# Down projection by block products: the sums of the blocks on VectorE instead of Pool

**Profile.** The page is one execution under the profiler, slowest core; times in us unless marked ns, Lnnn a source line. Parts: engine busy times, 40 slices in busy tenths (PEclk is TensorE's granted clock), DMA queues, the critical chain, the costliest instruction groups (busy, mean ns, idle before and its releaser), DMA issues. The chain is left out here.

```text
span 3197.3 us, 47959 instructions
## 1 busy us (share of the span) xinstructions
PE 2928.6 (92%) x17652; PEld 2619.4 (82%) x17652; DVE 1697.6 (53%) x3044; ACT 1207.5 (38%) x2588; POOL 1187.1 (37%) x1364
## 2 busy tenths in 40 slices
PE   8999799979899999878899997997989999997787
PEld 6877688868899999756678886887879999996566
DVE  3223188865655555466642221887575555546565
ACT  4223277733322222323343232776242222223234
POOL 1000288834445444247400001332434544434562
PEclk9999899989999999989999998999999999999899
DMA  4799577644632221642327885776322222246233
GB/s 161 169 217 248 174 258 250 214 138 135 194 97 82 64 83 49 234 144 77 99 89 195 251 203 200 264 261 206 110 87 76 79 67 83 63 143 199 95 97 124
DMA packets 459831, 477.80 MB, mean 149 GB/s; under 512 B 38432, under 2 KB 351808, under 8 KB 455376
## 3 DMA queue, kind: packets, MB, share of 16 engines
q1 hardware_dynamic: 459600, 474.75, 48.4%
HBM read 322.60 MB, written 165.81 MB: 153 GB/s over the span
## 5 line engine op out<-in xcount | busy, mean ns | idle before, releaser
L213 PE MATMUL ffn_bank<-ffn_x,ffn_w 128*128 128x320 f32 (+1 forms) x2464 | 734.3, 298 | 17.4 <-DVE ffn_p L2214 6.2
L214 PE MATMUL ffn_bank<-ffn_x,ffn_w 128*128 128x320 f32 (+1 forms) x2464 | 732.2, 297 | 0.0
L215 PE MATMUL ffn_bank<-ffn_x,ffn_w 128*128 128x320 f32 (+1 forms) x2464 | 732.1, 297 | 0.0
L213 PEld LDWEIGHTS ffn_bank<-ffn_x,ffn_w 128*128 128x128 f32 x2464 | 470.3, 191 | 19.9 <-issue 14.0
L214 PEld LDWEIGHTS ffn_bank<-ffn_x,ffn_w 128*128 128x128 f32 x2464 | 470.7, 191 | 0.1
L215 PEld LDWEIGHTS ffn_bank<-ffn_x,ffn_w 128*128 128x128 f32 x2464 | 470.4, 191 | 0.0
L213 PE MATMUL ffn_bank<-ffn_dw,ffn_dx 128*128 128x512 f32 x704 | 293.5, 417 | 109.1 <-DVE ffn_dx L2242 100.5
L214 PE MATMUL ffn_bank<-ffn_dw,ffn_dx 128*128 128x512 f32 x704 | 286.7, 407 | 0.0
L215 PE MATMUL ffn_bank<-ffn_dw,ffn_dx 128*128 128x512 f32 x704 | 286.7, 407 | 0.0
L213 PEld LDWEIGHTS ffn_bank<-ffn_dw,ffn_dx 128*128 128x128 f32 x704 | 139.3, 198 | 167.0 <-issue 87.9
L1798 POOL TENSOR_TENSOR ffn_s<-ffn_s,ffn_p 128x256 f32<-128x256 f32 x88 | 74.8, 850 | 336.0 <-DVE ffn_p L2223 336.0
(11 more groups left out here) (281 smaller groups left out, 6731.9 us busy)
## 6 DMA issues: line engine op xcount, KB each, us to landing
ffn_dr<-in_w_down SPq DMA_DIRECT2D x198, 256.0 KB, 2.8
ffn_raw<-in_w_gate_up SPq DMA_DIRECT2D x88, 512.0 KB, 5.2
ffn_ar<-attn_turned SPq DMA_DIRECT2D x36, 512.0 KB, 5.4
fox_ks<-k_split SPq DMA_DIRECT2D x16, 1088.0 KB, 5.1
band_ks<-k_split SPq DMA_DIRECT2D x16, 1088.0 KB, 5.1
hidden<-ffn_s SPq DMA_DIRECT2D x44, 288.0 KB, 2.1
hidden<-ffn_u SPq DMA_DIRECT2D x44, 288.0 KB, 2.3
qkvw_raw<-in_w_a_in SPq DMA_DIRECT2D x5, 2048.0 KB, 9.6
```

The source lines that it names most:

```text
L213: pe.matmul(out, xh, wh, start=first, stop=False, skip_group_check=joined)
L214: pe.matmul(out, xh, wl, start=False, stop=False, skip_group_check=joined)
L215: return pe.matmul(out, xl, wh, start=False, stop=last, skip_group_check=joined)
```

**Starting point.**

| | before |
|---|---|
| median of the runs | 3189.1 us |
| the profiled execution's own time | 3199.06 us |
| its span | 3197.3 us |
| TensorE matmul busy | 2928.6 us (92%) |
| VectorE busy | 1697.6 us (53%) |
| Pool busy | 1187.1 us (37%) |
| first matmul of the down stage, idle before | 109.1 us in both blocks, 100.5 us ended by the hidden low part on VectorE |

**Task.**

```python
def swiglu(x, w_gate_up, w_down):
    gate, up = jnp.split(x @ w_gate_up, 2, axis=-1)
    return (jax.nn.silu(gate) * up) @ w_down

# in the loop over the layers, for the prompt and for the streams
h = h + swiglu(rms_norm(h, g_ffn[l]), w_gate_up[l], w_down[l])
```

**Change tried.** All sums of the down stage except `add_first` (product 1's additions to the residual rows) are issued by VectorE. They keep their waits. The loop of VectorE places them by step: the weight sum of step x+3 comes first, then the weight low part of step x+2 and the hidden low part of step x, then the sums of hidden blocks and of results.

```diff
-                for c in range(FC):
-                    third_x(c)
                 for n in range(12):
                     add_first(n)
-                for x in range(step(7, 0), step(3, 0)):
-                    p, c = product_of(x), x % FC
-                    if step(6, 0) <= x + 4 < step(3, 0):
-                        weight_sum(x + 4)
-                    if p == 7:
-                        second_x(c)
-                        if c < 7:
-                            first_x(c)
-                    if p == 6:
-                        if c < 4:
-                            first_x(7 + c)
-                        elif c < 8:
-                            take_seventh(c - 4)
-                    if p == 4 and 2 <= c < 6:
-                        add_both(c - 2)
-                    if step(4, 7) <= x < step(4, 7) + FC:
-                        fourth_x(x - step(4, 7))
...
+                def weight_sum(s):
+
+                    c, raw_ = s % FC, ws_raw[s % WS]
+                    dve.wait_ge(dw_in[s % WS], weight_loads(s))
+                    if product_of(s) == 5:
+                        ins = dve.tensor_tensor(out=raw_[:, 1, :], in0=raw_[:, 1, :], in1=raw_[:, 0, :], op=ALU.subtract)
+                    else:
+                        dve.wait_ge(dwl_ready, s - FC + 1)
+                        ins = dve.tensor_tensor(out=tsum[:, c, :], in0=tsum[:, c, :], in1=raw_[:, 1, :],
+                                                 op=ALU.add if product_of(s) == 6 else ALU.subtract)
+                    ins.then_inc(t_made, 1)
...
                 for x in range(2, STEPS):
-                    if product_of(min(x + 3, STEPS - 1)) == 7:
+                    p, c = product_of(x), x % FC
+                    ahead = product_of(min(x + 3, STEPS - 1))
+                    if ahead == 7:
                         third_weight((x + 3) % FC)
+                    elif ahead in (6, 4, 5):
+                        weight_sum(x + 3)
                     if x + 2 < STEPS:
                         weight_low(x + 2)
                     hidden_low(x)
                     if x == step(2, 0):
                         streams_out(0)
+                    if p == 2:
+                        third_x(c)
                     if x == step(7, 0):
                         streams_out(1)
-                    for p, after in ((2, 7), (4, 5)):
-                        if 0 <= x - step(after, 0) < 4:
-                            block_out(p, x - step(after, 0))
+                    if p == 7:
+                        if c < 4:
+                            block_out(2, c)
+                        second_x(c)
+                    if p == 6:
+                        if c < 4:
+                            take_seventh(c)
+                        else:
+                            first_x(c - 4)
+                    if p == 4:
+                        if c < 4:
+                            add_both(c)
+                        elif c < 8:
+                            first_x(3 + c)
+                        else:
+                            fourth_x(c - 8)
+                    if p == 5:
+                        if c < 4:
+                            block_out(4, c)
+                        else:
+                            fourth_x(c - 1)
+                        if c == 10:
+                            fourth_x(10)
```

More of the change, by code:

```diff
@@ L1846, in _ @@
                                 third_sum(f + 1)
[L1847 to L1881, removed]
                 def add_first(n):
@@ L2232, in third_weight, with third_x, second_x @@
                                       ).then_inc(t3_made, 1)
+                def third_x(c):
+                    dve.wait_ge(hx_in[group(XG, c)], 32)
+                    dve.wait_ge(hy_in[group(YG, c)], 16)
+                    low = hidden_part(c, 1)[:, 0:WC]
+                    dve.tensor_tensor(out=low, in0=hidden_part(c, 0)[:, 0:WC], in1=low, op=ALU.subtract
+                                       ).then_inc(s3_made, 1)
+                def second_x(c):
+                    dve.wait_ge(dxl_ready, step(7, c) + 1)
+                    dve.wait_ge(hy_in[group(YG, FC + c)], 16)
+                    low = hidden_part(c, 1)[:, 0:WC]
+                    dve.tensor_tensor(out=low, in0=hidden_part(FC + c, 1)[:, 0:WC], in1=low, op=ALU.subtract
+                                       ).then_inc(s2_made, 1)
@@ new lines, in first_x, with fourth_x @@
+                def first_x(c):
+                    dve.wait_ge(s2_made, c + 1)
+                    up = hidden_part(c, 0)[:, 0:WC]
+                    dve.tensor_tensor(out=up, in0=up, in1=hidden_part(c, 1)[:, 0:WC], op=ALU.add).then_inc(s1_made, 1)
+                def fourth_x(c):
+                    up = hidden_part(FC + c, 0)[:, 0:WC]
+                    dve.tensor_tensor(out=up, in0=up, in1=hidden_part(c, 1)[:, 0:WC], op=ALU.subtract
+                                       ).then_inc(s4_made, 1)
@@ new lines, in take_seventh, with add_both @@
+                def take_seventh(j):
+                    dve.wait_ge(m_kept, 4 + j + 1)
+                    dve.wait_ge(first_added, 12)
+                    dve.tensor_tensor(out=rows_of(UPPER[j], 1), in0=rows_of(UPPER[j], 1), in1=kept2[j][:],
+                                       op=ALU.subtract).then_inc(seventh_added, 1)
+                def add_both(j):
+                    dve.wait_ge(m_kept, 8 + j + 1)
+                    dve.tensor_tensor(out=rows_of(LOWER[j], 0), in0=rows_of(LOWER[j], 0), in1=kept2[j][:],
+                                       op=ALU.add).then_inc(both_added, 1)
```

**Effect.** The kernel now needs 1.4% more time.

With the change the kernel takes 3237.05 us (median of four runs, 3229.86 to 3243.18) against 3190.69 us before (four runs, 3186.13 to 3199.49). The ratio is 1.0136, 95% interval 1.0111 to 1.0162: slower by about 43 us by this ratio, by 46.4 us from median to median. The profiled execution of the changed kernel took 3229.86 us with a span of 3228.1 us, 30.8 us above the span of the kernel before. That execution is the fastest of the changed kernel, and the profiled one of the kernel before, at 3199.06 us, is slower than three of its four runs; so the traces show some two thirds of the 46.4 us.

What follows compares the result with a forecast made beforehand. VectorE's wait for weight loads was to bound down-projection steps: per block +5 us (products 6, 4), +8 us (product 5), about 5 us back (products 2, 7), net +8 us, +16 us in all; 3205 us, range 3155 to 3245.

Steps and rivals of the forecast that it cites:

- VectorE's total hardly grows, since its own work is no longer stretched: Both feed-forward blocks: 85 sums per block move to VectorE; without Pool beside it, a subtraction takes 0.69 us, not 1.75.
- 3.8 us each against 3.55: Down projection, products 6 and 4: waiting for the load in VectorE's order makes two steps take 7.6 us.
- +5 us: Products 6 and 4 of a block: the longer steps add this over their 22 steps.
- +8 us: Product 5, two blocks loaded: steps of 4.85 us against 4.0 add this over some nine steps; also the net per block.
- Less contention should give back about 5 us: Products 2 and 7 of a block: less contention between VectorE and Pool was to save this time.
- The way to the other side that the prediction named: Loads land in time; four VectorE operations bound steps at 2.8 us instead of 3.55, 33 per block; near 3143 us; faster 0.32.

**Why the prediction was right in direction and short in size.**

**The main cause is the place of the weight sums in VectorE's order.** They wait there for loads that are issued only two steps earlier, ahead of the low part that TensorE needs next. Putting only these 33 sums per block on VectorE and leaving all others on Pool made the kernel slower by 74 us (3264.03 against 3189.75 us). Leaving all sums on VectorE and moving only the weight sum behind the hidden low part brought the changed kernel from 3237.05 to 3150.3 us. The wait for the loads in products 6, 4 and 5 of the first block went from 61.1 to 10.1 us with that.

**"VectorE's total hardly grows, since its own work is no longer stretched": right.** VectorE's busy time rose by 8.6 us for 170 more operations. The hidden low part of 128x512 takes 0.68 us in products 6, 4 and 5 throughout. Beside Pool the same operation had taken 1.75 us at 1464.05 in the kernel before; it began 0.49 us after this sum of Pool:

```profile
1463.56 1.69 POOL L1879 TENSOR_TENSOR ffn_tsum<-ffn_tsum,ffn_dr 128x512 f32<-128x512 f32 x1
```

The Trainium skill, page SBUF — State Buffer, section Who interferes with whom, says that a VectorE instruction with two SBUF inputs contends with a GpSimd instruction (GpSimd is Pool here) that reads SBUF, and that the order of issue decides which of them has to wait. This case's traces agree that the two contend: 0.68 us alone, 1.75 us beside Pool, and 1.178 us on average for an addition once Pool had the weight sums back.

**"3.8 us each against 3.55" in products 6 and 4: right mechanism, too small.** The loop over two steps was put together as a load of 2.62 us, three VectorE operations of 2.07 us, matmuls of 2.73 us and 0.2 us of signals, 7.6 us in all. Measured, a step of product 6 takes 4.47 us (49.2 / 11) and one of product 4 takes 4.30 us, 8.6 to 8.9 us for two. The term that was mis-sized most is the step of 2.73 us, which holds for matmuls at a steady 0.23 us from one to the next. Of ten rounds in the first block five kept to that, with a first step of 2.82 to 2.89 us, and took 7.62 to 8.50 us, 8.0 on average; in the other five a run of the first step's matmuls came 0.43 us apart, the step took 4.16 to 4.41 us and the round 9.5 us on average. Over all ten the step means 3.59 us and the round 8.73. The load was longer too, but by less: from issue to the sum 2.56 to 3.39 us in six rounds of product 6, 2.84 us on average. VectorE's three operations took 1.9 us. The 0.2 us of signals was an estimate without a row; in one round 0.15 us passed from the hidden low part to the matmul and 0.09 us from the end of the step to the load. The two products cost 16.7 us in the first block and 17.2 us in the second, where +5 us was said.

**"+8 us" in product 5: too large.** It cost 3.9 us in the first block (47.0 to 50.9 us) and 6.4 us in the second (44.4 to 50.8 us). The step was said to be 4.85 us against 4.0 before. It is 4.63 and 4.62 us, and before it was 4.27 and 4.04 us; the 4.0 was read from a window that also held steps of product 3.

**"Less contention should give back about 5 us" in products 2 and 7: half right.** It gave 6.7 us in the second block (1.5 in product 2, 5.2 in product 7). In the first it gave nothing (0.9 us less in product 2, 1.4 us more in product 7). VectorE stands before a load of two blocks in product 7 too, a wait that the kernel before already had, and the two blocks differ in the clock: with the change product 7 had a granted clock of 0.87 in the first block and 1.00 in the second, before 0.86 in both. In the last steps of product 7 the first weight sums for product 6 wait as well, 6.7 us in the first block and 4.8 us in the second. Why the time came back in the second block alone is left open.

**The sum.** For one block +8 us was forecast, +16 us in all; the whole stage of seven products measured +20.3 us in the first block (321.8 to 342.1) and +15.9 us in the second (317.9 to 333.8). Over both blocks products 6 and 4 cost 33.9 us where 10 was said, product 5 cost 10.3 where 16 was said, and products 2 and 7 gave back 6.2 where 10 was said, so the errors partly cancel. Outside the two stages the profiled execution was 5 us shorter. From median to median the kernel lost 46.4 us, about three times the forecast; that 3237.05 us lies within 3155 to 3245 is owed to the width of the range and not to the sum.

**The way to the other side that the prediction named existed, but not in this order of operations.** It said that if the loads landed in time, steps bound by four VectorE operations, 2.8 us instead of 3.55, would bring 3143 us (0.75 us over 66 steps give 3140). With the weight sum one place later, behind the hidden low part, the loop runs over three steps, a step of product 6 takes 2.93 us, and the kernel takes 3150.3 us. The time is near, but what bounds the step is another engine: over the 32.2 us of product 6 TensorE was busy 31.23 us and VectorE 28.18.

**What to carry to other kernels.**

An operation that waits for a load is not moved to an engine by its cost alone. On the engine that feeds TensorE, its wait holds up everything behind it, so it goes behind what is needed next, or onto an engine that has time to wait: with only the weight sums back on Pool, Pool stood 68 of 120 us before the loads in three products, and the kernel was still faster than before (3177.31 against 3189.75 us). When two engines slow each other down, taking all the work to the faster one can pay (3150.3 against 3189.75 us), provided the order is written anew for one engine; how much of that gain is contention and how much is the order was not measured apart. And a loop through a load cannot be sized with the matmul times of a steady stretch alone: here half of the rounds had slower ones.

**What the runs showed of the hardware that was not expected.**

Idle time of TensorE cost more than its own length. In products 6, 4 and 5 of the first block the changed kernel's TensorE waited 33.2 us in 15 waits, the kernel before 19.7 us in 17. What ended most of it, before and after (us in total, times, longest):

```profile
PE ffn_bank L213 <- DVE ffn_dx L2242: 16.8, 16, 2.3
```

```profile
PE ffn_bank L213 <- DVE ffn_dx L2223: 31.4, 14, 2.7
```

In product 6 the granted clock was 0.90 with the change and 1.00 before, although the kernel before also had idle time there, 6.9 us in eight waits of at most 1.6 us. With the change the waits ahead of the ten rounds in products 6 and 4 were 1.79 to 2.74 us. In five rounds a run of the matmuls behind the wait came 0.43 us apart, the lower of the two levels (1.2 GHz), and the spacing was back at 0.23 us (2.4 GHz) by the second step. The length of the wait alone does not tell which: behind 1.92 us the matmuls slowed, behind 1.94 us twice they did not. About a third of the loss in these products, 7.1 of 20.6 us, is longer matmul time. With the weight sum behind the hidden low part the granted clock was 1.00 in all three windows. The Trainium skill, page TensorE: Matmul & The Clock Gate, section Part 1: The HAM clock gate, describes a gate with just these two levels; the spacings of 0.43 and 0.23 us agree with it.
